# Gathering three expert groups' tokens in one pass, and returning their results through DRAM by row index

## The edit

The one-hot matrices of groups 1 to 3 become one tile of 384 columns. The tokens' rows are split into `x_hi` and `x_lo`, and during group 0 all three groups are gathered at once, in 32 matmuls of 384 columns whose operands are split ones, instead of float32 ones of 128 columns for each group. ACT copies the result into staging tiles, from which it and DVE make each group's operands by the end of the group before. The results of groups 0 to 2 are no longer scattered by matmul: they are copied whole into `y_f`, stored into a DRAM tensor `y_rows` by GpSimd's queue, read back by row index by an indirect DMA in group 3, and added to the residual on DVE (at halves 8 and 11 of group 3). Group 3 keeps its scatter. Only its selection is turned. Each group turns its last expert's hidden activations inside the half before the last, ahead of the last three matmuls.

```diff
+            for g in range(NG - 1):                         # GpSimd
+                pool.wait_ge(y_whole, 2 * (g + 1))
+                pool.dma_start(y_rows[P * g:P * g + P, :], y_f[:]).then_inc(y_stored, 16)
+            pool.wait_ge(rows_known, 1)
+            pool.wait_ge(xglo_ready, operand_steps(NG - 1, 1))
+            pool.wait_ge(y_stored, 16 * (NG + 1))
+            for t in range(T):
+                pool.indirect_dma_start(returned[:, t, :], None, y_rows,
+                                        bass.IndirectOffsetOnAxis(ap=row_i[:, t:t + 1], axis=0))\
+                    .then_inc(y_returned[t], 16)
...
+            def staged(b):                                  # ACT
+                h, k = divmod(b, 4)
+                act.wait_ge(rest_gathered, h + 1)
+                act.activation(x_staged[h][:, k, :, :].rearrange("p g s -> p (g s)"), ps[:, 4 + k, 0:(NG - 1) * P],
+                               ACT.Copy, scale=g_ffn[:, b:b + 1]).then_inc(staged_ready, 1)
...
-                    if what == "down" and e == EPG - 1 and more:
-                        turned_hi(e, g)
-                        gathered_hi(g + 1, 0)
+                    if what == "up1" and e == EPG - 1 and more:
+                        staged_hi(g + 1, 0)
+                    if what == "down" and e == EPG - 2:
+                        turned_hi(e + 1, g)
+                        if more:
+                            staged_hi(g + 1, 1)
+                    if g == 0 and 1 <= j <= 4:
+                        x_split_hi(j - 1)
+                    if g == 0 and 10 <= j < 14:
+                        staged(j - 10)
+                    if g == 0 and 15 <= j < 19:
+                        staged(j - 11)
...
+                act.activation(y_f[:, 0:BANK], ps[:, 2, :], ACT.Copy).then_inc(y_whole, 1)
...
+                    if g == 0 and j == 5:                   # DVE
+                        rows_of_tokens()
+                    if g == NG - 1 and j in (8, 11):
+                        t = (j - 8) // 3
+                        dve.wait_ge(y_returned[t], 16)
+                        dve.tensor_tensor(xs[:, t, :], xs[:, t, :], returned[:, t, :], ALU.add).then_inc(returned_added, 1)
...
+                    if g == 0 and j in (2, 3, 5, 6):
+                        x_split_lo((2, 3, 5, 6).index(j))
...
+            def gather_rest(h):                             # TensorE
...
+                for k in range(4):
+                    if h:
+                        pe.wait_ge(staged_ready, k + 1)
+                    for t in range(T):
+                        for part in (x_hi, x_lo):
+                            ins = pe.matmul(ps[:, 4 + k, 0:(NG - 1) * P], part[:, t, 4 * h + k, :],
+                                            sel_r[:, t, :], start=t == 0 and part is x_hi,
+                                            stop=t == T - 1 and part is x_lo)
+                ins.then_inc(rest_gathered, 1)
...
-                for g in range(NG):
-                    ins = turn_sel(4 + g // 2, SEQ * (g % 2), g)
-                ins.then_inc(selT_done, 1)
+                turn_sel(4, 0, NG - 1).then_inc(selT_done, 1)
...
                         for k in range(2):
+                            if e == EPG - 2 and c and k:
+                                turn_hidden(EPG - 1, g)
...
-                        if e == EPG - 2 and c == 0 and not more:
-                            turn_hidden(EPG - 1, g)
...
-                    if what == "down" and e == EPG - 1 and more:
-                        turn_hidden(e, g)
-                        gather(g + 1, 0)
-                    expert_half(j, g, more)
-                    if what == "up1" and e == 0 and g and g < NG:
-                        scatter(g - 1).then_inc(scattered, 1)
-                if more:
-                    gather(g + 1, 1)
-
+                    if g == 0 and j in (9, 14):
+                        gather_rest((j - 9) // 5)
+                    expert_half(j, g)
```

More of the change, by code:

```diff
@@ L101, in trunk @@
     dn_d = w_down[0].rearrange("e (p k) n -> e p (k n)", k=DE // P)
+    y_rows = nc.dram_tensor("y_rows", (P * (NG - 1) + 1, D), F32).ap()
     with ExitStack() as ctx:
@@ L190, in trunk @@
         mix.close()
-        sel = sb("sel", [P, T, SLOTS])
-        selT = sb("selT", [P, NG + 1, SEQ], F32R)
+        sel_first = sb("sel_first", [P, T, P])
+        sel_r = sb("sel_r", [P, T, (NG - 1) * P], F32R)
+        sel_late = sb("sel_late", [P, T, P])
+        selT = sb("selT", [P, 2, SEQ], F32R)
+        sb("maps_to_a_kilobyte", [P, (NG - 1) * SEQ])
         silu = sb("silu", [P, 2, DE])
@@ L205, in trunk @@
         xf = sb("xf", [P, T, KD, P])
+        split = ExitStack()
+        x_lo = sb("x_lo", [P, T, KD, P], F32R, split)
+        split.close()
+        whole_y = ExitStack()
+        y_f = sb("y_f", [P, D], F32, whole_y)
+        whole_y.close()
         y_hi = sb("y_hi", [P, D], F32R)
@@ L219, in trunk @@
         router = ExitStack()
-        x1T = sb("x1T", [P, KD, SEQ], F32, router)
+        turned = ExitStack()
+        x1T = sb("x1T", [P, KD, SEQ], F32, turned)
+        turned.close()
+        whole = ExitStack()
+        x_hi = sb("x_hi", [P, T, KD, P], F32R, whole)
+        whole.close()
+        second = ExitStack()
+        x_second = sb("x_second", [P, KD // 2, NG - 1, P], F32, second)
+        second.close()
+        returned = sb("returned", [P, T, D], F32, router)
         lg = sb("lg", [P, T, NR], F32, router)
@@ L234, in trunk @@
         ssq_half = sb("ssq_half", [P, 2, T], F32, router)
+        row_of = sb("row_of", [P, NG], F32, router)
+        row_f = sb("row_f", [P, 3, T], F32, router)
+        row_i = sb("row_i", [P, T], I32, router)
+        zeros = sb("zeros", [1, BANK], F32, router)
+        x_first = sb("x_first", [P, KD // 2, NG - 1, P], F32, router)
         router.close()
+        x_staged = (x_first, x_second)
         raw_landed = [sem(f"raw_landed{i}") for i in range(RAW_E)]
@@ L337, in trunk @@
         tokens_gathered = sem("tokens_gathered")
+        x_hi_ready = sem("x_hi_ready")
+        x_lo_ready = sem("x_lo_ready")
+        rest_gathered = sem("rest_gathered")
+        staged_ready = sem("staged_ready")
         xghi_ready = sem("xghi_ready")
@@ L347, in trunk @@
         ylo_ready = sem("ylo_ready")
-        scattered = sem("scattered")
+        y_whole = sem("y_whole")
+        y_stored = sem("y_stored")
+        rows_known = sem("rows_known")
+        y_returned = [sem(f"y_returned{t}") for t in range(T)]
+        returned_added = sem("returned_added")
         output_done = sem("output_done")
@@ L418, in gathered, with sel, operand_steps @@
             return ps[:, h if g else h + 2 * (k // 2), P * k:P * k + P]
+        def sel(t, g):
+            if g == 0:
+                return sel_first[:, t, :]
+            if g == NG:
+                return sel_late[:, t, :]
+            return sel_r[:, t, P * (g - 1):P * g].bitcast(F32)
+        def operand_steps(g, h):
+            if g == 0:
+                return 4 * (h + 1)
+            if g < NG:
+                return KD + 2 * (g - 1) + h + 1
+            return KD + 2 * (NG - 1) + 4 * (h + 1)
         def joined(banks):
@@ L544, in _ @@
             then(pool.tensor_scalar(idx_g[:], slot_f[:, 0:NG], BIG, None, ALU.add))
+            pool.tensor_scalar(row_of[:], slot_f[:, 0:NG], float(P), None, ALU.mult)
             pool.tensor_scalar(idx_e[:], slot_f[:, 0:EPG], BIG, None, ALU.add).then_inc(index_ready, 1)
@@ L550, in _ @@
                 for t in range(T):
-                    pool.tensor_scalar(sel[:, t, P * g:P * g + P], slot_f[:], gt[:, 4, t, g:g + 1], None, ALU.is_equal)\
+                    pool.tensor_scalar(sel_r[:, t, P * (g - 1):P * g], slot_f[:], gt[:, 4, t, g:g + 1], None, ALU.is_equal)\
                         .then_inc(sel_ready, 1)
+            then(pool.memset(zeros[:], 0.0))
+            for c in range(2):
+                pool.dma_start(y_rows[P * (NG - 1):, BANK * c:BANK * c + BANK], zeros[:]).then_inc(y_stored, 16)
+            for g in range(NG - 1):
[8 more added lines that the diff above has]
+                    .then_inc(y_returned[t], 16)
             root(5)
@@ L733, in gathered_hi @@
             def gathered_hi(g, h):
-                act.wait_ge(tokens_gathered, 2 * g + h + 1)
+                act.wait_ge(tokens_gathered, 2 * min(g, 1) + h + 1)
                 for k in range(4):
@@ L739, in gathered_hi, with x_split_hi, staged_hi @@
                         .then_inc(xghi_ready, 1)
+            def x_split_hi(i):
+                t, k0 = i // 2, 4 * (i % 2)
+                act.activation(x_hi[:, t, k0:k0 + 4, :], xf[:, t, k0:k0 + 4, :], ACT.Copy).then_inc(x_hi_ready, 1)
+            def staged(b):
[3 more added lines that the diff above has]
+                               ACT.Copy, scale=g_ffn[:, b:b + 1]).then_inc(staged_ready, 1)
+            def staged_hi(g, h):
+                act.wait_ge(half_used, N_MIX + PER_GROUP * (g - 1) + order.index((f"up{h}", EPG - 1)) + 1)
```

(122 more changed lines are left out.)

## What the kernel has to compute

```python
for e in range(N_EXPERTS):                       # 32 experts
    gu = t @ w_gate_up[e]                        # 1024 -> 512
    y = (jax.nn.silu(gu[:, :D_EXPERT]) * gu[:, D_EXPERT:]) @ w_down[e]   # 256 -> 1024
    out = out + combine[:, e:e + 1] * y
...
x = x + hier_moe(...)
return rmsnorm(x, final_norm)
```

## The kernel as it stood

| what | value |
|---|---|
| time, median of 3 runs (lowest to highest) | 557.03 us (556.04 to 557.08) |
| the profiled execution's own time, and its span | 556.46 us, 554.6 us |
| PE busy (share of the span) | 540.2 us (97%) |
| DVE busy | 423.6 us (76%) |
| ACT busy | 350.8 us (63%) |
| POOL busy | 27.1 us (5%) |
| mean DMA rate | 258 GB/s, 143.04 MB |

### Profiler output for the unedited kernel

How to read it: one execution, slowest core, us unless ns; L and a number is a source line. 1 busy time by engine, 2 the same in 40 slices (tenths; PEclk the granted TensorE clock), 3 DMA queues, 4 the chain that set the end, 5 groups by cost and what they waited for, 6 DMA issues and landing times.

```text
span 554.6 us, 6946 instructions
## 1 busy us (share of the span) xinstructions
PE 540.2 (97%) x2775; PEld 461.6 (83%) x2775; DVE 423.6 (76%) x474; ACT 350.8 (63%) x383; POOL 27.1 (5%) x63
## 2 busy tenths in 40 slices
PE   7999999999999999999999999999999999999992
PEld 7999998888888888887888888888888888888881
DVE  3983778866645657588898879889788998888965
ACT  4943636844544344476677776777677777777743
POOL 4341000000000000021000000000000000000000
PEclk8999999999999999999999999999999999999997
DMA  8986653653356465484999988999889999799302
GB/s 289 383 287 213 226 169 138 207 169 112 123 159 212 161 204 173 151 342 161 353 330 379 372 301 304 382 365 372 322 300 351 381 379 340 266 356 383 125 1 79
DMA packets 35252, 143.04 MB, mean 258 GB/s; under 512 B 3000, under 2 KB 5104, under 8 KB 22800
## 3 DMA queue, kind: packets, MB, share of 16 engines
q1 hardware_dynamic: 34144, 141.30, 70.5%
q0 software_dynamic: 640, 1.23, 0.7%
q10 hardware_dynamic: 432, 0.01, 0.0%
HBM read 141.49 MB, written 1.05 MB: 257 GB/s over the span
## 4 chain that ended last, share of the span: by engine, by line
issue 54%; PE 43%; DMA 1%; DVE 1%; POOL 1%; SPq 0%; POOLq 0%; DVEq 0%
PE ps L1281 37%; DMA xs<-in_x 1%; PE ps L1341 1%; PE ps L1363 1%; POOL sel L551 1%; PE ps L1478 1%; PE ps L1393 1%; PE ps L1402 0%; PE ps L1353 0%; PE ps L1386 0%; PE ps L1541 0%; PE ps L1371 0%; PE ps L1377 0%; PE ps L1416 0%; POOLq L103 0%
## 5 line engine op out<-in xcount | busy, mean ns | idle before, releaser
L832 DVE TENSOR_TENSOR w_lo<-raw,w_hi 128x2048 fp32r<-128x2048 f32 (+2 forms) x98 | 220.1, 2248 | 72.0 <-ACT w_hi L568 70.2
L568 ACT ACTIVATE w_hi<-raw 128x2048 fp32r<-128x2048 f32 (+2 forms) x98 | 183.6, 1882 | 83.3 <-PE ps L1281 81.9
L1281 PE MATMUL ps<-w_hi,xg_hi 128*128 128x512 f32 x192 | 77.0, 401 | 1.0 <-DVE xg_lo L1118 1.0
L1281 PE MATMUL ps<-w_hi,xg_lo 128*128 128x512 f32 x192 | 75.1, 391 | 0.0
L1281 PE MATMUL ps<-w_lo,xg_hi 128*128 128x512 f32 x192 | 74.8, 390 | 0.0
L1281 PE MATMUL ps<-w_hi,hT_hi 128*128 128x512 f32 (+2 forms) x192 | 74.0, 386 | 0.0
L1281 PE MATMUL ps<-w_hi,hT_lo 128*128 128x512 f32 (+2 forms) x192 | 72.5, 378 | 0.0
L1281 PE MATMUL ps<-w_lo,hT_hi 128*128 128x512 f32 (+2 forms) x192 | 72.4, 377 | 0.0
L1281 PEld LDWEIGHTS ps<-w_hi,xg_hi 128*128 128x128 f32 x192 | 36.3, 189 | 8.2 <-issue 1.2
L1281 PEld LDWEIGHTS ps<-w_hi,xg_lo 128*128 128x128 f32 x192 | 36.0, 188 | 7.8
L1281 PEld LDWEIGHTS ps<-w_lo,xg_hi 128*128 128x128 f32 x192 | 36.1, 188 | 6.7
(11 more groups left out here) (286 smaller groups left out, 925.3 us busy)
## 6 DMA issues: line engine op xcount, KB each, us to landing
raw<-in_w_gate_up SPq DMA_DIRECT2D x52, 1024.0 KB, 5.0
raw<-in_w_in SPq DMA_DIRECT2D x22, 1024.0 KB, 5.2
raw<-in_w_down SPq DMA_DIRECT2D x20, 1024.0 KB, 5.2
raw_more<-in_w_gate_up SPq DMA_DIRECT2D x12, 1024.0 KB, 5.0
raw_more<-in_w_down SPq DMA_DIRECT2D x12, 1024.0 KB, 5.2
raw<-in_w_o SPq DMA_DIRECT2D x4, 1024.0 KB, 5.0
raw<-in_w_c_out SPq DMA_DIRECT2D x2, 1024.0 KB, 5.6
raw<-in_w_b_out SPq DMA_DIRECT2D x2, 1024.0 KB, 5.0
```

Source lines behind the costliest of these rows:

```text
L568: act.activation(dst, src, ACT.Copy).then_inc(hi_ready, 1)
L832: dve.tensor_tensor(dst, src, hi, ALU.subtract).then_inc(lo_ready, 1)
L1281: ins = pe.matmul(dst, a, b, start=first and i == 0, stop=last and i == 2, skip_group_check=True)
```

## Forecast, written ahead of the run

PE was taken to bound the experts: 16.9 us removed, less 5.4 us of new gather, 1.2 us of border waits and 1.5 us of group 0 waiting, gives 8.8 us less: 548.0 us, range 544.5 to 552.5.

## On the chip

Run time stayed within half a per cent, down by 0.27%.

| | before | after |
|---|---|---|
| median, 20 runs each | 556.41 us | 554.88 us |
| ratio after to before (95% interval) | | 0.9973 (0.9964 to 0.9981) |
| profiled execution: time, span | 556.46 us, 554.6 us | 554.63 us, 552.6 us |

What follows compares the result with a forecast made beforehand.

Steps and rivals of the forecast that it cites:

- What leaves PE: Work removed from PE's order: six half gathers 10.2 us, three scatters 5.4 us, six turned selection tiles 1.3 us; 16.9 us.
- The six turned selection tiles: Six of eight selection tiles no longer turned on PE, at two passes of about 0.11 us each: 1.3 us less.
- The new gather's work on PE: 32 matmuls of 384 columns added on PE at 0.17 us each, together 5.4 us.
- the 2.7 us for new waits: PE waiting for its feeders: 1.2 us over the ends of groups 0 to 2, plus 1.5 us in group 0.
- 0.4 us at the end of each of groups 0 to 2: Last hidden tile, turning to use: ACT's 0.38 and DVE's 0.42 us behind only three matmuls, 0.68 us; 1.2 us in all.
- The 1.5 us allowed for DVE's new work in group 0: Waiting allowed for some 4 us of splits and row arithmetic in five halves; DVE has 9 us to spare in 70.
- PE is busy for the whole of a stretch, so each matmul taken out shortens the end: Through the experts, PE busy for all of 70 us: removed matmuls shorten the end if the feeders keep up.
- The DMA as the next limit: Weight stream: 25.2 MB per group of about 67 us asks 375 GB/s; eight halves of lead carry it, perhaps costing a microsecond.
- The way to a slower end: Group 3, half 8: rows return late, DVE waits, PE stands 10 us or more, near 560 us; slower by over 0.2%: 0.09.

## Afterwards

### Why the prediction was wrong

The prediction said that PE bounds the experts, so that what leaves PE's order shortens the time. It forecast 8.8 us less, 548.0 us in the end, of which 2.7 us were set aside for new waits. Measured was 554.88 against 556.41 us (ratio 0.9973, 0.9964 to 0.9981), outside its range of 544.5 to 552.5.

The main cause: the removed gathers and scatters stood at the groups' borders, where they covered the time in which ACT and DVE make the operands of the next matmuls. Without them PE waits there for short DVE operations (0.42 and 0.47 us) that stand behind 2.29 us weight splits in DVE's order. From the first expert matmul to the final scatter the kernel took 289.34 us before and 287.67 after, where PE's work alone gives 278.71: 9.0 us were lost again. When only the order of those short DVE operations, the place of one turned tile on PE and the time of the added rows were changed, with the work the same, the stretch took 280.06 us and the kernel 0.9829 of the kernel before, 546.69 us.

- What leaves PE, right but for a small term. Six half gathers at 1.70 us and three scatters at 1.81 us were read rightly. The six turned selection tiles gave 0.66 us, not 1.3: the prediction counted two passes a tile, as the gather's float32 matmuls have, but the eight tiles left eight records, 0.91 us in all. 16.3 us left instead of 16.9.
- The new gather's work on PE, right: 5.66 us against 5.4. With it PE had 10.6 us less to do in the experts; by the profile its busy time fell by 9.2 us.
- The step that failed: the 2.7 us for new waits, where 9.0 us were lost. The prediction counted 0.4 us at the end of each of groups 0 to 2, for the last turned tile between its turning and its use; that wait was there, 0.33 us. It did not see that the same border has two more waits, each for a tile behind a split: 0.72 us before the last tile is turned, which the change also put three matmuls (0.68 us) earlier in PE's order, and 0.60 us for the first tile of the next group, where the scatter had stood. With what PE loses in getting going again behind each wait, a border lost 2.2 us and not 0.4. Group 3 lost 1.7 us where nothing was counted: 0.64 us of waiting at its first tile, 0.33 us at its last, which the change turns three matmuls later than before, and 0.7 us of restarts and time not told apart. The trace of before showed the cover: there the first hidden tile of group 2 was ready 0.9 us before PE turned it, with 1.81 us of scatter ahead of that. With eight idle matmuls put back in each scatter's place the experts took only 2.90 us more for 5.43 us of matmuls, and the three waits for the first tile went. With the last tile made ahead of the split on DVE, and turned even earlier on PE, both waits at the last expert of groups 0 to 2 went and the experts took 3.19 us less (kernel 551.45 us): DVE's order is what held that tile.
- The 1.5 us allowed for DVE's new work in group 0: that term was roughly right. The wait behind the row arithmetic was 0.93 us, 1.2 with its restart. The other part of that group's 2.9 us is again its border.
- PE is busy for the whole of a stretch, so each matmul taken out shortens the end: this reading was the root of the failed step. A full PE says that its feeders are in time with the present order, not that they have room. DVE was at 61.06 of 70 us, and PE's spare matmuls were what let it be late by a microsecond at the borders. Throughput wasn't the limit: in the reordered kernel group 2 takes 67.54 us, as PE's work alone says (67.67). It was the place in the queue. The Trainium skill, "TensorE: Matmul & The Clock Gate", section "Architectural detail: the array is 16× 32×32, not 1× 128×128", has ScalarE and VectorE as strict first-in-first-out queues. By that rule, the trace agrees: `hid` was ready to start at 394.76 us and started when the split ended, at 396.47.
- The DMA as the next limit, its best slices being 379 to 383 GB/s: wrong. Those were no ceiling, as slices after the change show 421 to 426 GB/s, and no wait of an expert matmul names a weight.
- The way to a slower end, rows that come back late through queues full of weights, did not show in the changed kernel: the first addition started at 496.42 us without a wait. But it was near. With the border waits removed and the additions at the same halves, DVE waited 4.48 us for them, PE stood 4.57 us, and the kernel took 0.9945 of the kernel before; with the additions six halves later it took 0.9829. The stretch of group 3 was 6.5 us longer with the early additions: the 4.57 us, and behind them an estimated 2.2 us for 4.5 us at a granted clock of 0.52. So the mechanism is real, at a smaller price than the 10 us or more that the prediction put on it.

### What to carry to other kernels

Before taking work out of the busiest engine, look at what it covers: for each operand that its next instructions need, read how long before its use it is ready, and compare that with the piece taken out. Where an in-order engine makes both long and short operands, the short ones that the bottleneck waits for go ahead of the long ones that are needed three steps later; removing one wait by such a move shows the next, so it pays only when the chain is followed to its end. A round trip through DRAM needs its use placed by the time that it takes, and with a margin, as a kernel that gets faster elsewhere will come to it earlier.

### What the runs showed of the hardware

- The DRAM round trip of a 512 KB tile beside the weight stream was long. In the reordered kernel whose additions still stood at halves 8 and 11, the last store was issued at 471.66 us, the first indirect read (another 512 KB) at 482.24, and the rows were there at about 495.5: 24 us. In the changed kernel a store took 8.6 us in the median and an indirect read 8.9 and 12.6.
- Weights from HBM moved at up to 428 GB/s over a slice of 13.6 us, in the fastest of these kernels. The Trainium skill, "DMA: Bandwidth & Descriptors", section "Where 436 GB/s comes from", has 435 GB/s as the ceiling of the SBUF side and about 358, half of what an HBM stack gives, as the limit of HBM for one core. The traces of the changed kernel and of the reordered ones, with one core at work, agree with the first and not with the second: each has at least two slices of 421 to 428 GB/s.
- PE's granted clock was 0.52 of full speed, the lower level of 1.2 GHz, in the 4.5 us that followed 4.57 us without a matmul, and 1.00 again from 504.2 us on. In windows around waits of 0.3 to 1.6 us, in the changed kernel and two reordered ones, it was 1.00.
